# Attention scores of two heads issued in turn from the two partition halves

**Trace summary.** One profiled execution on the slowest core, in us unless ns is written; L12 is line 12 of the kernel. 1 busy time (PEld: TensorE's weight loads), 2 busy tenths in 40 slices (PEclk: granted clock), 3 DMA queues, 4 the chain that ended last, 5 costly groups with the idle time before them and its releaser, 6 DMA issues.

```text
span 564.4 us, 6908 instructions; the slowest of 8 cores (558.6 to 564.4 us)
## 1 busy us (share of the span) xinstructions
PE 533.6 (95%) x2673; PEld 450.1 (80%) x2673; DVE 428.1 (76%) x459; ACT 349.2 (62%) x415; POOL 92.6 (16%) x122
## 2 busy tenths in 40 slices
PE   2999999899999899999998999999999999999995
PEld 2988886678778677888787899897989778888884
DVE  2687965998798978899688876368752877877785
ACT  4775684456837455646577667446755586766764
POOL 0122131643453333163000000000000000000000
PEclk9989899879999899898989999988889988888899
DMA  8943826468233941475689830479685999299921
GB/s 201 318 152 133 283 75 144 157 151 296 75 150 96 272 154 75 134 239 205 230 273 324 310 150 1 190 283 280 253 273 227 305 333 355 95 310 340 358 85 38
DMA packets 18672, 117.47 MB, mean 208 GB/s; under 512 B 2192, under 2 KB 2640, under 8 KB 5968
## 3 DMA queue, kind: packets, MB, share of 16 engines
q1 hardware_dynamic: 18640, 117.03, 62.6%
HBM read 116.47 MB, written 0.56 MB: 207 GB/s over the span
## 4 chain that ended last, share of the span: by engine, by line
PE 82%; DVE 6%; DMA 5%; ACT 4%; issue 1%; POOL 1%; SPq 0%; ACTq 0%; DVEq 0%
PE ps L366 24%; PE ps L369 23%; PE ps L370 23%; PE ps L854 2%; DMA work<-x_all_dram 2%; DMA work<-sums_dram 2%; DVE work L2065 2%; PE ps L680 1%; ACT w_hi L342 1%; PE ps L724 1%; DMA ring<-w_all_dram 1%; PE ps L839 1%; ACT work L1230 1%; DVE ring L348 1%; PE ps L700 1%
## 5 line engine op out<-in xcount | busy, mean ns | idle before, releaser
L348 DVE TENSOR_TENSOR ring<-ring,w_hi 128x2048 fp32r<-128x2048 f32 x69 | 160.4, 2329 | 30.3 <-ACT w_hi L342 29.8
L342 ACT ACTIVATE w_hi<-ring 128x2048 fp32r<-128x2048 f32 x69 | 132.2, 1919 | 48.5 <-PE ps L370 41.9
L366 PE MATMUL ps<-tokens,w_hi 128*128 128x512 f32 (+2 forms) x288 | 107.1, 372 | 4.3 <-DVE ring L348 2.5
L369 PE MATMUL ps<-tokens,w_hi 128*128 128x512 f32 (+2 forms) x288 | 102.9, 357 | 0.0
L370 PE MATMUL ps<-tokens,ring 128*128 128x512 f32 (+2 forms) x272 | 98.3, 361 | 0.0
L1230 ACT ACTIVATE work<-ps 128x512 f32<-128x512 f32 (+3 forms) x88 | 47.4, 554 | 76.6 <-PE ps L370 31.6
L2065 DVE SCALAR_TENSOR_TENSOR work<-work,taps,work 128x512 f32<-128x512 f32 (+1 forms) x96 | 77.3, 807 | 6.0 <-POOL work L1853 3.3
L366 PE MATMUL ps<-w_hi,work 128*128 128x512 f32 x164 | 71.2, 434 | 1.8 <-DVE work L1963 1.8
L370 PE MATMUL ps<-w_hi,work 128*128 128x512 f32 x164 | 69.8, 426 | 0.0
L366 PEld LDWEIGHTS ps<-tokens,w_hi 128*128 128x128 f32 x288 | 58.6, 203 | 13.6 <-issue 4.8
L369 PEld LDWEIGHTS ps<-tokens,w_hi 128*128 128x128 f32 x288 | 58.5, 203 | 7.4 <-issue 1.3
(11 more groups left out here) (208 smaller groups left out, 868.0 us busy)
## 6 DMA issues: line engine op xcount, KB each, us to landing
ring<-w_all_dram SPq DMA_DIRECT2D x69, 1024.0 KB, 7.5
late<-w_all_dram SPq DMA_DIRECT2D x14, 1024.0 KB, 9.2
tokens<-w_all_dram SPq DMA_DIRECT2D x11, 1024.0 KB, 12.4
work<-sums_dram SPq DMA_DIRECT2D x8, 512.0 KB, 7.5
work<-w_all_dram SPq DMA_DIRECT2D x4, 1024.0 KB, 13.9
work<-x_all_dram SPq DMA_DIRECT2D x4, 512.0 KB, 8.6
ring<-w_all_dram SPq DMA_DIRECT2D x2, 512.0 KB, 10.8
late<-g_ssm_dram SPq DMA_DIRECT2D x1, 1024.0 KB, 7.8
```

Of the source, the lines that this page charges most:

```text
L342: act.activation(m.w_hi[:, u % NR_HI], m.raw[SLOT[u]], ACT.Copy).then_inc(sem["w_hi_ready"], 1)
L348: dve.tensor_tensor(m.w_lo[SLOT[u]], m.raw[SLOT[u]], m.w_hi[:, u % NR_HI].bitcast(F32), ALU.subtract).then_inc(sem["w_lo_dve"], 1)
L366: mm = pe.matmul(out, l_hi, r_hi, start=start, stop=False)
L369: pe.matmul(out, l_hi, r_lo, start=False, stop=False)
```

**Timings so far.**

| | before |
|---|---|
| Time, median of 2 runs | 568.7 us (568.32 to 569.08) |
| Profiled execution, its own time | 566.18 us |
| Its span on the slowest core (core 3) | 564.4 us (cores 558.6 to 564.4) |
| Mean granted TensorE clock, core 3 | 0.903 |
| TensorE (PE) busy | 533.6 us, 95% |
| Weight loads (PEld) busy | 450.1 us, 80% |
| VectorE (DVE) busy | 428.1 us, 76% |
| ScalarE (ACT) busy | 349.2 us, 62% |
| The chain that ended last | PE 82%, DVE 6%, DMA 5%, ACT 4% |

**Task.**

```python
def windowed_gqa(q, k, v, sink):
    ...
    s = jnp.einsum('bnqgrd,bnkgd->bngrqk', qb, kb).astype(jnp.float32) * (HEAD_DIM ** -0.5)
    ...
    bias = -slopes[None, :, :, None, None] * dist[:, None, None].astype(jnp.float32)
    s = jnp.where(valid[:, None, None], s + bias, -jnp.inf)
    sink_b = sink.astype(jnp.float32).reshape(ATT_KV_HEADS, ATT_REP)[None, None, :, :, None, None]
    m = jnp.maximum(jnp.max(s, axis=-1, keepdims=True), sink_b)
    p = jnp.exp(s - m)
    denom = jnp.sum(p, axis=-1, keepdims=True) + jnp.exp(sink_b - m)
    probs = (p / denom).astype(v.dtype)
    o = jnp.einsum('bngrqk,bnkgd->bnqgrd', probs, vb)
    return o.reshape(b, L, ATT_WIDTH)
```

**Change tried.** In each set of eight heads, the heads are reordered: a head of the lower partition half is followed by one of the upper half. The two are issued together by `score_pair`, which takes the first of the three matmuls for both heads, then the second for both, then the third. Each head keeps its own PSUM bank, and each waits for its bank as before. The biases, the sinks, the value head that is picked and the rows of the weight `w_br_attn` (on the host) follow the new order.

```diff
+def head_at(n):
+
+    it, i = divmod(n, HALF_HEADS)
+    return it * HALF_HEADS + i % 2 * REP + i // 2
...
-    def score(it, i):
-        n, half = it * HALF_HEADS + i, slice(i // REP * HD, (i // REP + 1) * HD)
-        if n >= 2:
-            pe.wait_ge(sem["s_read"], n - 1)
-        at = REP * it + i % REP
-        product(pe, ps[:, 4 + n % 2, 0:KEYS], (m.q_t[half, at], m.q_lo[half, at]), (m.k_att[half, it], m.k_lo[half, it]),
-                True, True).then_inc(sem["s_done"], 1)
+    def score_pair(it, rep):
+
+        n, at = it * HALF_HEADS + 2 * rep, REP * it + rep
+        passes = ((m.q_t, m.k_att), (m.q_t, m.k_lo), (m.q_lo, m.k_att))
+        for step, (q, k) in enumerate(passes):
+            for half in range(2):
+                rows = slice(half * HD, (half + 1) * HD)
+                if step == 0 and n + half >= 2:
+                    pe.wait_ge(sem["s_read"], n + half - 1)
+                mm = pe.matmul(ps[:, 4 + half, 0:KEYS], q[rows, at], k[rows, it], start=step == 0, stop=step == 2)
+                if step == 2:
+                    mm.then_inc(sem["s_done"], 1)
...
-        for i in range(first, first + 2):
-            score(it, i)
+        score_pair(it, first // 2)
...
-            g = (it * HALF_HEADS + i) // REP
+            g = 2 * it + i % 2
...
     def read_score(n):
         dve.wait_ge(sem["s_done"], n + 1)
+        head = head_at(n)
         dve.scalar_tensor_tensor(m.s_att[:, n // HALF_HEADS, n % HALF_HEADS], m.con[:, CON_DIST:CON_DIST + KEYS],
-                                 -2.0 ** (-8.0 * (n + 1) / HEADS), ps[:, 4 + n % 2, 0:KEYS], ALU.mult,
+                                 -2.0 ** (-8.0 * (head + 1) / HEADS), ps[:, 4 + n % 2, 0:KEYS], ALU.mult,
                                  ALU.add).then_inc(sem["s_read"], 1)
...
+    wa = a["w_br_attn"][0].reshape(KVH // 2, 2, REP, HD, D).transpose(0, 2, 1, 3, 4).reshape(D, D)
```

More of the change, by code:

```diff
@@ L2727, in weight_stream @@
     for name, units in (("mk", stationary_units(kv[:, :D])), ("mv", narrow_units(kv[:, D:])),
-                        ("wa", row_units(a["w_br_attn"][0])), ("wo", row_units(a["w_out"][0])),
+                        ("wa", row_units(wa)), ("wo", row_units(a["w_out"][0])),
                         ("wq", row_units(a["w_q_cross"][0])), ("wc", row_units(a["w_o_cross"][0])),
@@ L2805, in lay_out @@
             "w_dt": steps[:, order].reshape(KT, P, 2 * SSMH).transpose(1, 0, 2).reshape(P, -1),
-            "rows": np.concatenate([a_log[pick], dt_bias[pick], a["d_skip"].ravel(), a["attn_sink"].ravel()]),
+            "rows": np.concatenate([a_log[pick], dt_bias[pick], a["d_skip"].ravel(), a["attn_sink"].ravel()[[head_at(n) for n in range(HEADS)]]]),
         })
```

**Predicted.** TensorE was taken to set the pace from 299 to 347 us. Of 4.2 us for eight pairs, six keep 3.1, less a quarter 2.4: 568.7 - 2.4 = 566.3 us, range 563.8 to 569.3.

**Outcome.** Faster: a run takes 0.56% less time than it did.

| | before | after |
|---|---|---|
| Time, median | 567.78 us (24 runs) | 564.4 us (25 runs) |
| Ratio to before | | 0.9944 (95% interval 0.9928 to 0.996) |
| Profiled execution, its own time | 566.18 us | 565.68 us |
| Span, slowest core | 564.4 us (core 3) | 563.9 us (core 4) |
| Granted clock, die medians | 0.908 and 0.911 | 0.903 and 0.905 |

The account below looks back on a forecast made before the run.

Parts of the forecast that it names:

- A product costs its step: 48 score products, 299 to 347 us: each holds TensorE for 0.175 us, not its shown 0.34; about 8.4 us, not 17.
- Two halves that stream side by side: Score products in opposite row halves: six steps become three, saving 0.52 us for each pair, 4.2 us for eight.
- A quarter taken off: From the six remaining pairs' 3.1 us, for possibly incomplete overlap: own weight loads of 0.18 us; leaves 2.4 us.
- The first pair's saving: Pair at 300.15 us: its saving becomes a longer wait for VectorE, already 1.65 us before the transposes at 310.10.
- The second pair's saving: Behind the second pair TensorE waits again until 312.74 us; what this pair saves becomes a longer wait.
- The reads of VectorE: VectorE's 0.55 us per score stands behind other work and pairs are separated; the later first result should cost little.
- The order of issue: Score products reordered, none removed, so that neighbouring products use opposite row halves of the array and can stream together.
- the third to the eighth pair: The six pairs left after the first two: 3.1 us, less a quarter, gives 2.4 us kept at the end.
- The strongest way to the other side: No overlap; each pair's first score 0.35 us later, passed on by VectorE at eight pairs: 2.8 us more, 571.5 us.

**Why the prediction was right, and where it was off.**

The main cause of the gain: with two consecutive heads in opposite partition halves, their score products stream through the two row halves of TensorE at the same time, and a pair of heads holds TensorE for 0.72 to 0.81 us in place of 1.24 where neither VectorE nor a bank holds it. On a core with nearly equal clock in both profiles the stretch of the eight pairs shrank from 40.52 to 37.56 us, 2.96 us; the measured gain is 3.2 us (2.3 to 4.1). On another chip, where the kernel before took 560.31 us, the same alternation inside one half gave 561.42 us, a ratio of 1.0027: no gain. There, with every product tripled, 96 more products cost 16.4 us in the old order and about 7.1 us in the new one.

The forecast was a gain of 2.4 us, 566.3 us in a range of 563.8 to 569.3, and the measured 564.4 us lies in it. The forecast stood on 568.7 us for the kernel before, the median of two runs; with 24 runs that is 567.78, which makes 0.9 us of the 1.9 us between 566.3 and 564.4. Its steps:

- A product costs its step of 0.175 us, not its shown length. This held: 96 more products added 16.4 us, 0.17 us each. By the lengths of 0.34 us the possible gain would have been put at twice what it is.
- Two halves that stream side by side turn six steps into three, 0.52 us a pair. This held: on that core four of the eight pairs went from about 1.24 to 0.72 or 0.73 us, a fifth to 0.81.
- A quarter taken off, because each product has its own weight load of 0.18 us and the overlap might be incomplete. This step failed. Two products that start together take as long as one, 0.44 and 0.34 us, and the three steps of a pair start 0.28 and 0.17 us apart, as the first three products of a pair did before. (The sum is also slightly off: 3.1 us less a quarter is 2.3, not 2.4.)
- The first pair's saving becomes a longer wait for VectorE. This held on some cores and failed on others. Where ScalarE's rounding of a weight unit, which stands in the chain ahead of VectorE's work, had waited for a product of TensorE behind the first pair, all of it moved ahead together: on two cores the second pair began 10.69 and 10.78 us after the first, not 11.28, and the wait in between was 1.1 us, 1.1 and 1.2 before. On the other six cores of the new kernel's profile, the slowest among them, the chain began with a DMA. On the slowest the second pair began 11.26 us after the first, as before (11.28), though TensorE was granted more clock there (1.00 from 300 to 306 us, where it had 0.81), and the wait grew from 1.1 to 1.9 us. On one of the six 0.43 us stayed. Which of the two holds in the timed runs is not shown.
- The second pair's saving becomes a longer wait. This held: the wait behind it went from 0.17 to 0.79 us, and the interval was 1.49 and 1.58 us. The transposes that VectorE's low part needs stand ahead of this pair, so the pair was only filling a wait.
- The reads of VectorE should cost little. This missed at one pair. Both banks of a pair become ready at the same time and VectorE reads them one after the other, 0.55 us each. The seventh pair, with only four transposes between it and the sixth, waited for both: its first product began 0.71 us after the first of these transposes (0.58 before), and its second bank held it until it had taken 1.19 us, which leaves 0.06 us of its 0.52. With that pair moved behind a key product it took 0.73 us.
- The order of issue: the forecast took it that neighbouring products must use opposite halves. Not needed: with the three products of one head issued ahead of the three of the other, a pair still took 0.73 us and the kernel 557.14 us against 560.31 (ratio 0.9952). What was needed is that consecutive heads lie in opposite halves.

That the third to the eighth pair came out so near the forecast is luck in part. It had 3.1 us for these six and took a quarter off for an overlap that might be incomplete; they gave 2.47 us on that core (2.45 to 2.50 on six cores), but the overlap was complete, and what is missing is the bank of the seventh pair, 0.46 and 0.13 us, and 0.08 us at the fourth pair, whose cause stays open. The first pair added up to 0.59 us, and 0.09 us were lost behind the second: 2.97 us in all on that core.

The strongest way to the other side, no overlap and each pair's first score ready 0.35 us later, was priced at 2.8 us. That mechanism was run by itself, as alternation in the same half: it cost 1.5 us (ratio 1.0027, 1.0008 to 1.0046, of 560.31 us), about half of that price; which of the later scores cost it was not split.

**What to carry to other kernels.**

Two products that use 64 rows each cost one step if they lie in opposite row halves and no more than three products of the one half still wait ahead of the first of the other, as far as seen here; reorder whole heads or tiles to get there. Price a pipelined matmul by the distance of starts. Then ask for each place whether TensorE's time there is on the path: a wait whose chain starts ahead of the work swallows the saving, one whose chain starts behind it passes the saving on, and a consumer that reads two results one after the other becomes the next limit when both come at once.

**What was not expected of the hardware.**

TensorE does not start products strictly in the order of issue when they use different row halves. With three products of the lower half issued ahead of three of the upper, all six ran as three steps (rows of two records at 311.82, 312.10 and 312.28 us). With nine ahead of nine, the upper half started with the sixth product of the lower, and 18 products took 14 steps, 2.75 us, where 18 products issued in turn took 9 steps, 1.78 us.

The Trainium skill, page "TensorE: Matmul & The Clock Gate", section "The mechanism", says that products in different row groups run concurrently, a few ns apart at their starts. The rows agree: two products in 0.45 us, where one takes 0.44. The same section says that matmuls start and end strictly in program order and are never reordered. There the page and the trace differ, and the measurement decides: a product of the free half was seen to pass two and three products of the busy half.

A product that waits for a semaphore did hold back what stood behind it, though: in the seventh pair of the changed kernel the lower head's second product started with the upper head's first, at 327.34 us, just after VectorE's reads (from 326.26, 1.02 us long) had ended:

```profile
326.87 0.91 PE L828 MATMUL ps<-k_att,q_t 64*128 64x384 f32 x2
327.34 0.44 PE L828 MATMUL ps<-o_hi,q_t 64*128 64x384 f32 x1
327.62 0.33 PE L828 MATMUL ps<-k_att,o_lo 64*128 64x384 f32 x1
327.62 0.34 PE L828 MATMUL ps<-o_hi,q_t 64*128 64x384 f32 x1
```
